# A two-layer encoder with seven-product gate and up matrices: the first output block added up in PSUM, with other banks for the products

## The diff under test

The kernel does the same matmuls in the same order. Product 2 (A12 B21) is now accumulated by TensorE onto product 0 (A11 B11) in the same PSUM bank, after ScalarE has copied product 0 to `first_p`; VectorE's addition for the first output block is gone, once for each of the 72 sets of seven products. For the gate, ScalarE now reads that sum from PSUM when it applies Silu. The seven products use banks 0, 1, 0, 2, 1, 2, 0 (gate) and 3, 4, 3, 6, 4, 6, 7 (up) instead of three banks in turn. Bank 4 is also a bank of `down`, so two waits are new: before product 0 of every set TensorE waits until VectorE has added all downs issued so far to `y`, and before the first down of a block it waits until two output blocks of the last pair are done. The wait for ScalarE's copy comes before product 2 instead of product 3.

```diff
--- before.py
+++ after.py
@@ -183,10 +183,11 @@
 PRODUCTS7 = (("A11", "B11"), ("S2", "T2"), ("A12", "B21"), ("S3", "T3"), ("S1", "T1"), ("A22", "T4"), ("S4", "B22"))
 PAIR_UNIT = {"B11": (0, 0), "B21": (0, 1), "T3": (1, 0), "B22": (1, 1), "T1": (2, 0), "T2": (2, 1), "T4": (3, 0)}
 
-PAIR_BANKS = ((0, 1, 2), (3, 6, 7))
-
-
-PAIR_OUT = ((2, 2, 0, 1), (4, 5, 1, 0), (5, 6, 0, 0), (6, 7, 1, 1))
+
+PAIR_BANKS = ((0, 1, 0, 2, 1, 2, 0), (3, 4, 3, 6, 4, 6, 7))
+
+PAIR_OUT = ((0, 0, 1), (4, 1, 0), (5, 0, 0), (6, 1, 1))
+PAIR_STEP = (2, 4, 5, 6)
 
 SUM_STEPS = [(1, "h"), (1, "l"), (1, "s"), (3, "h"), (3, "l"), (3, "s"), (1, "p"), (2, "h"),
              (2, "l"), (2, "s"), (3, "p"), (2, "p"), (4, "h"), (4, "l"), (4, "s"), (4, "p")]
@@ -226,6 +227,7 @@
         self.q = {}
         self.d = {}
         self.pairs = {}
+        self.rows_before = []
         self.lat, self.lat_turn = {}, {}
         self.up_start, self.up_end, self.out_start, self.out_end = [], [], [], []
         self.freed = {}
@@ -311,6 +313,7 @@
 
         m, u = len(s.pairs), UNIT["pair", b, c, g, 0]
         s.pairs[b, c, g] = m
+        s.rows_before.append(len(s.d))
         for i in range(7):
             s.weights(until=u + (0, 2, 2, 2, 2, 3, 3)[i])
             s.add(2.08, "pair", b, c, g, i, m)
@@ -1104,11 +1107,11 @@
 
         @block.tensor
         def _(pe):
-            def mm3(out, a, m, start, stop):
-
-                pe.matmul(out, a[0], m[0], start=start, stop=False)
-                pe.matmul(out, a[0], m[1], start=False, stop=False)
-                return pe.matmul(out, a[1], m[0], start=False, stop=stop)
+            def mm3(out, a, m, start, stop, onto=False):
+
+                pe.matmul(out, a[0], m[0], start=start, stop=False, skip_group_check=onto)
+                pe.matmul(out, a[0], m[1], start=False, stop=False, skip_group_check=onto)
+                return pe.matmul(out, a[1], m[0], start=False, stop=stop, skip_group_check=onto)
 
             def keep_busy(bank, count, by=ident):
 
@@ -1153,22 +1156,24 @@
             def winograd(b, c, g, i, m):
                 u, (a, w) = UNIT["pair", b, c, g, 0], PRODUCTS7[i]
                 unit_, column = PAIR_UNIT[w]
+                no = m // 2
                 if i == 0:
 
-                    pe.wait_ge(pair_done if g else gate_done, 4 * (m // 2))
+                    pe.wait_ge(pair_done if g else gate_done, 4 * no)
+                    pe.wait_ge(y_done, work.rows_before[m])
                 pe.wait_ge(w_split, u + (1, 3, 3, 3, 3, 4, 4)[i])
                 if a[0] == "S":
                     pe.wait_ge(sum_step, 16 * FFNS.index(b) + SUMS_READY[int(a[1])])
 
-                if i == 3:
+                if i == 2:
                     pe.wait_ge(pair_first, m + 1)
-                elif i == 5 and g:
-                    pe.wait_ge(pair_done, 4 * (m // 2) + 1)
-                elif i >= 4:
-                    pe.wait_ge(pair_sum, 7 * m + i - 3)
+                elif i in (4, 5):
+                    pe.wait_ge(pair_sum, 6 * m + i - 3)
+                elif i == 6 and g == 0:
+                    pe.wait_ge(gate_done, 4 * no + 1)
                 for k in range(4):
-                    mm = mm3(ps[:, PAIR_BANKS[g][i % 3], 0:HALF], unit(u + unit_, column * WIDE + k * P, P),
-                             [input_block(a, j, k) for j in range(2)], k == 0, k == 3)
+                    mm = mm3(ps[:, PAIR_BANKS[g][i], 0:HALF], unit(u + unit_, column * WIDE + k * P, P),
+                             [input_block(a, j, k) for j in range(2)], k == 0 and i != 2, k == 3, i == 2)
                 mm.then_inc(pair_full, 1)
 
             def down(b, n, t, h, j, d):
@@ -1204,6 +1209,9 @@
                         if n == 0:
                             pe.wait_ge(up_done, work.q[b, k, t // 3] + 1)
                         elif k % 2 == 0:
+                            if t == 0 and k == 0:
+
+                                pe.wait_ge(pair_done, 4 * (work.pairs[b, c0 + nc_ - 2, 1] // 2) + 2)
                             pe.wait_ge(pair_done, 4 * (work.pairs[b, c0 + k, 1] // 2) + (3 if t == 0 else 4))
                     if SUBS[b] == "ffn":
                         src, w = both(hid, k, toks(t)), unit(row_unit(b, c0 + k, h), k % 2 * WIDE, WIDE)
@@ -1464,22 +1472,26 @@
                                ).then_inc(h_hi, 1)
 
             def winograd(b, c, g, i, m):
-                no = m // 2
+                no, bank = m // 2, ps[:, PAIR_BANKS[g][i], 0:HALF]
                 if i == 0:
                     act.wait_ge(pair_full, 7 * m + 1)
                     if m > 0:
-                        act.wait_ge(pair_sum, 7 * m)
-                    act.activation(first_p[:, :], ps[:, PAIR_BANKS[g][0], 0:HALF], ACT.Copy).then_inc(pair_first, 1)
-                elif i in (2, 4, 5, 6):
-                    o = (2, 4, 5, 6).index(i)
-                    _, n, chunk, half = PAIR_OUT[o]
-                    if g == 0:
-                        act.wait_ge(pair_sum, 7 * m + n)
+                        act.wait_ge(pair_sum, 6 * m)
+                    act.activation(first_p[:, :], bank, ACT.Copy).then_inc(pair_first, 1)
+                elif i in PAIR_STEP and g == 0:
+                    o = PAIR_STEP.index(i)
+                    if o == 0:
+                        act.wait_ge(pair_full, 7 * m + 3)
+                        act.wait_ge(pair_prod, 4 * no)
+                        act.activation(gates[0], bank, ACT.Silu).then_inc(gate_done, 1)
+                    else:
+                        act.wait_ge(pair_sum, 6 * m + PAIR_OUT[o][0])
                         act.activation(gates[o], gates[o], ACT.Silu).then_inc(gate_done, 1)
-                    else:
-                        act.wait_ge(pair_prod, 4 * no + o + 1)
-                        act.activation(hid[:, 0, hid_chunk(c) + chunk, cols(half)], ps[:, PAIR_BANKS[1][i % 3], 0:HALF],
-                                       ACT.Copy).then_inc(pair_hi, 1)
+                elif i in PAIR_STEP:
+                    o = PAIR_STEP.index(i)
+                    _, chunk, half = PAIR_OUT[o]
+                    act.wait_ge(pair_prod, 4 * no + o + 1)
+                    act.activation(hid[:, 0, hid_chunk(c) + chunk, cols(half)], bank, ACT.Copy).then_inc(pair_hi, 1)
 
             def block_sum(b, n):
                 i, part = SUM_STEPS[n]
@@ -1747,64 +1759,61 @@
                                   ALU.subtract).then_inc(up_done, 1)
 
             def winograd(b, c, g, i, m):
-                no = m // 2
-
-                def bank(k):
-                    return ps[:, PAIR_BANKS[g][k % 3], 0:HALF]
+                no, bank = m // 2, ps[:, PAIR_BANKS[g][i], 0:HALF]
 
                 def summed(out, other):
 
-                    dve.tensor_tensor(out, bank(i), other[:, :], ALU.add).then_inc(pair_sum, 1)
-
-                def out_of(o):
-
-                    return bank(PAIR_OUT[o][0]) if g else gates[o]
+                    dve.tensor_tensor(out, bank, other[:, :], ALU.add).then_inc(pair_sum, 1)
 
                 def times_gate(o):
-                    if g:
-                        dve.wait_ge(pair_sum, 7 * m + PAIR_OUT[o][1])
-                        dve.wait_ge(gate_done, 4 * no + o + 1)
-                        dve.tensor_tensor(out_of(o), gates[o], out_of(o), ALU.mult).then_inc(pair_prod, 1)
+
+                    if o > 0:
+                        dve.wait_ge(pair_sum, 6 * m + PAIR_OUT[o][0])
+                    dve.wait_ge(gate_done, 4 * no + o + 1)
+                    dve.tensor_tensor(bank, gates[o], bank, ALU.mult).then_inc(pair_prod, 1)
 
                 def low(o):
-                    if g:
-                        _, _, chunk, half = PAIR_OUT[o]
-                        at_ = hid_chunk(c) + chunk
-                        dve.wait_ge(pair_hi, 4 * no + o + 1)
-                        dve.tensor_tensor(hid[:, 1, at_, cols(half)], out_of(o), hid[:, 0, at_, cols(half)].bitcast(F32),
-                                          ALU.subtract).then_inc(pair_done, 1)
-
-                if i == 6:
+
+                    _, chunk, half = PAIR_OUT[o]
+                    at_ = hid_chunk(c) + chunk
+                    dve.wait_ge(pair_hi, 4 * no + o + 1)
+                    dve.tensor_tensor(hid[:, 1, at_, cols(half)], ps[:, PAIR_BANKS[1][PAIR_STEP[o]], 0:HALF],
+                                      hid[:, 0, at_, cols(half)].bitcast(F32), ALU.subtract).then_inc(pair_done, 1)
+
+                if g and i == 6:
                     low(2)
                 if i > 0:
                     dve.wait_ge(pair_full, 7 * m + i + 1)
                 if i == 1:
                     dve.wait_ge(pair_first, m + 1)
                     summed(r_sum[:, :], first_p)
-                elif i == 2:
-                    if g == 0:
-
-                        dve.wait_ge(pair_prod, 4 * no)
-                    summed(out_of(0), first_p)
+                elif i == 2 and g:
                     times_gate(0)
                 elif i == 3:
```

(69 more changed lines are left out.)

## The program it belongs to

```python
def rms_norm(x, g):
    xf = x.astype(jnp.float32)
    y = xf * lax.rsqrt(jnp.mean(xf * xf, axis=-1, keepdims=True) + NORM_EPS)
    return (y * g.astype(jnp.float32)).astype(x.dtype)

def swiglu(x, w_gate, w_up, w_down):
    return (jax.nn.silu(x @ w_gate) * (x @ w_up)) @ w_down

def encoder_layer(x, ffn1, mix_pre_g, mixer_fn, mixer_params, mix_post_g, ffn2):
    pre1, wg1, wu1, wd1, post1 = ffn1
    x = x + FFN_RESIDUAL_WEIGHT * rms_norm(swiglu(rms_norm(x, pre1), wg1, wu1, wd1), post1)
    x = x + rms_norm(mixer_fn(rms_norm(x, mix_pre_g), *mixer_params), mix_post_g)
    pre2, wg2, wu2, wd2, post2 = ffn2
    x = x + FFN_RESIDUAL_WEIGHT * rms_norm(swiglu(rms_norm(x, pre2), wg2, wu2, wd2), post2)
    return x
```

## The kernel as it stood

| what | value |
|---|---|
| time, median of 3 runs | 2707.74 us (2707.21 to 2708.25) |
| span of the profiled execution | 2705.6 us |
| TensorE matmuls busy | 2659.2 us, x14476 |
| VectorE busy | 1400.8 us (52%), x2546 |
| ScalarE busy | 951.9 us (35%), x1580 |
| GpSimd busy | 1575.1 us (58%), x852 |
| granted TensorE clock | 9 tenths or more of full speed in each of the 40 slices |
| longest groups of waits of TensorE | 10.1 us and 8.4 us (turns between sub-blocks), 4.2 us (`y` at L1834) |

### One profiled run, no edit

The page is one execution under the profiler, slowest core; times in us unless marked ns, Lnnn a source line. Parts: engine busy times, 40 slices in busy tenths (PEclk is TensorE's granted clock), DMA queues, the critical chain, the costliest instruction groups (busy, mean ns, idle before and its releaser), DMA issues.

```text
span 2705.6 us, 36753 instructions
## 1 busy us (share of the span) xinstructions
PE 2659.2 (98%) x14476; PEld 2477.3 (92%) x14476; DVE 1400.8 (52%) x2546; ACT 951.9 (35%) x1580; POOL 1575.1 (58%) x852
## 2 busy tenths in 40 slices
PE   8999999999999999999999999999999999999998
PEld 8899999899879899999899999998899798999998
DVE  5643333679866543333764333337766576433335
ACT  4232332444343232232432322244344342323323
POOL 2576866768443585686536865684211325767665
PEclk9999999999999999999999999999999999999999
DMA  3222221323313121222321221241001222222213
GB/s 134 78 71 65 77 83 58 109 96 99 120 55 115 59 77 55 70 78 78 133 86 63 78 78 55 71 140 68 11 23 32 71 85 72 71 71 77 80 55 125
DMA packets 61946, 211.01 MB, mean 78 GB/s; under 512 B 8016, under 2 KB 11600, under 8 KB 61776
## 3 DMA queue, kind: packets, MB, share of 16 engines
q1 hardware_dynamic: 54384, 185.95, 20.8%
q10 hardware_dynamic: 7392, 22.71, 2.2%
HBM read 193.62 MB, written 12.58 MB: 76 GB/s over the span
## 4 chain that ended last, share of the span: by engine, by line
PE 84%; DVE 11%; issue 2%; ACT 1%; POOL 1%; DMA 1%; ACTq 0%; SPq 0%; DVEq 0%; POOLq 0%
PE ps L1109 27%; PE ps L1111 27%; PE ps L1110 27%; DVE raw_sum L1822 2%; DVE sum L1822 1%; DVE y L1829 1%; DVE x L1840 1%; PE ps L1226 1%; PE ps L1383 1%; DVE y L1846 1%; DVE ps L1962 1%; PE ps L1240 1%; DVE pair L1720 1%; POOL pacc L1096 0%; DVE xn L1893 0%
## 5 line engine op out<-in xcount | busy, mean ns | idle before, releaser
L1056 POOL TENSOR_TENSOR w_lo<-w_stage,w_hi 128x1024 fp32r<-128x1024 f32 (+1 forms) x455 | 1018.6, 2267 | 589.7 <-ACT w_hi L1445 583.6
L1109 PE MATMUL ps<-xn,w_hi 128*128 128x384 f32 x1920 | 644.3, 336 | 2.5 <-issue 1.6
L1110 PE MATMUL ps<-xn,w_hi 128*128 128x384 f32 x1920 | 642.5, 335 | 0.0
L1111 PE MATMUL ps<-xn,w_lo 128*128 128x384 f32 x1920 | 642.1, 334 | 0.0
L1445 ACT ACTIVATE w_hi<-w_stage 128x1024 fp32r<-128x1024 f32 (+1 forms) x455 | 436.4, 983 | 98.1 <-POOL w_stage L1067 54.7
L1109 PE MATMUL ps<-w_hi,hid 128*128 128x512 f32 x1056 | 412.7, 391 | 4.9 <-DVE y L1834 3.4
L1111 PE MATMUL ps<-w_hi,hid 128*128 128x512 f32 x1056 | 411.5, 390 | 0.0
L1110 PE MATMUL ps<-w_lo,hid 128*128 128x512 f32 x1056 | 411.3, 390 | 0.0
L1829 DVE TENSOR_TENSOR y<-y,ps 128x512 f32<-128x512 f32 x276 | 188.4, 686 | 343.6 <-PE ps L1111 343.3
L1109 PEld LDWEIGHTS ps<-xn,w_hi 128*128 128x128 f32 x1920 | 360.8, 188 | 5.8 <-issue 5.1
L1110 PEld LDWEIGHTS ps<-xn,w_hi 128*128 128x128 f32 x1920 | 360.8, 188 | 0.8
(11 more groups left out here) (219 smaller groups left out, 3872.1 us busy)
## 6 DMA issues: line engine op xcount, KB each, us to landing
w_stage<-weights SPq DMA_DIRECT2D x311, 512.0 KB, 3.7
x_kept<-x ACTq DMA_DIRECT2D x18, 512.0 KB, 2.6
x<-x_kept ACTq DMA_DIRECT2D x18, 512.0 KB, 7.6
g_pre<-rows SPq DMA_DIRECT2D x7, 512.0 KB, 5.4
spread_w<-spread_in SPq DMA_DIRECT2D x6, 576.0 KB, 6.5
late_spread_w<-spread_in SPq DMA_DIRECT2D x6, 576.0 KB, 6.5
x<-x_in SPq DMA_DIRECT2D x6, 512.0 KB, 8.1
g_post<-rows SPq DMA_DIRECT2D x6, 512.0 KB, 5.5
```

The source lines that it names most:

```text
L1056: pool.tensor_tensor(w_lo[:, s, 0:n], w_stage[:, s, 0:n], w_hi[:, s, 0:n].bitcast(F32), ALU.subtract).then_inc(w_split, 1)
L1109: pe.matmul(out, a[0], m[0], start=start, stop=False)
L1110: pe.matmul(out, a[0], m[1], start=False, stop=False)
L1111: return pe.matmul(out, a[1], m[0], start=False, stop=stop)
```

## Forecast, written ahead of the run

TensorE, its matmuls busy 98% of the span, was taken as the bound. Twenty delays of 1.03 to about 1.1 us (20.6 to 22 us), other terms 0, gave 2707.7 plus 21, 2729 us, range 2725 to 2732.5.

## Timing with the edit

Run time went up by 0.79%.

| kernel | time, median | range | ratio to before, 95% interval |
|---|---|---|---|
| before | 2707.99 us | 2707.21 to 2711.08 | |
| after | 2729.34 us | 2728.07 to 2729.52 | 1.0079 [1.0065, 1.0094] |

The account below looks back on a forecast made before the run.

Parts of the forecast that it names:

- TensorE sets the time and had no gap between downs and products: Where the change acts, TensorE's matmuls were said to be busy 98% of the span, the next product following 353.14 at 353.37.
- The size of one stall, 1.03 us, and about 1.1 us with the slower first matmul: Product 0 after the last down, waiting for VectorE's addition to y, was to start near 354.40 instead of 353.37.
- Twenty places, five in each of four SwiGLU blocks: Wherever pair products follow downs, the new wait was to delay TensorE, 20 times, 20.6 to 22 us in all.
- VectorE's 40 us of relief count for nothing: The 72 removed VectorE sums of 0.56 us, each after 1.52 us idle, were said to be off the path: 0 us.
- The earlier wait for ScalarE's copy is free: Before product 2, the copy of product 0 was said to have one whole product, 2.08 us, to finish: 0 us.
- The wait before the first down costs nothing: Before a block's first down, the result waited for was said to be ready about 0.2 us early: 0 us.
- No later wait absorbs the stalls: TensorE was said to have no later weight wait absorbing the 20 delays; otherwise near 2707 us, within 0.2% given chance 0.03.

## Afterwards

### Why the prediction was right

The prediction was 2729 us, and 2729.34 us was measured. The main cause of the loss is the new wait of TensorE, before the first product of gate, until VectorE has added the last down matrix product to `y`. With that wait alone put into the kernel before, it took 2728.94 us against 2707.46 us. With the wait asking for one addition fewer, the changed kernel took 2707.13 us. That the forecast came within 0.4 us is partly luck: the measured ratio leaves 17.6 to 25.5 us for the loss, and the terms found in the trace add up to 22.4 us, 21.2 us for the stalls and 1.2 us for the wait before the first down.

- **TensorE sets the time and had no gap between downs and products.** Right. Before, the first product matmul started 0.23 us after the last down matmul; after, 1.21 us.
- **The size of one stall, 1.03 us, and about 1.1 us with the slower first matmul.** Right: 0.98 us of later start and 0.08 us of a slower first matmul, 1.06 us. The hand-over from VectorE to TensorE was taken as 0.14 us from another place of the trace and was 0.10 us here.
- **Twenty places, five in each of four SwiGLU blocks.** Right: the timeline has 20 stalls of 0.82 to 0.83 us listed idle time, and 20 x 1.06 is 21.2 us of the 21.35 us measured.
- **VectorE's 40 us of relief count for nothing.** Right. With everything of the change kept and only the wait confined to the products of up, the kernel took 2707.31 us against 2707.46 us. With one VectorE addition more in each of the 72 sets of products, 33.5 us of work, the kernel before took 2707.53 us against 2707.99 us.
- **The earlier wait for ScalarE's copy is free, since the copy has a whole product to finish.** Right, and wide: one copy takes 0.49 us, and product 2 could start 2.25 us after the last matmul of product 0. With the copy done four times (2.06 us) the changed kernel lost 30.05 us, the kernel before nothing.
- **The wait before the first down costs nothing, since its result is ready about 0.2 us before it is needed.** Right in its effect on the time, not quite in size. The result is ready near that early, but the hand-over to TensorE takes it all (0.26 us where this wait binds): at 16 places the first matmul of the first down takes 0.30 us to the next instead of 0.23 us, 1.2 us in all, which the sum put at 0. Asking for one output block more made the wait cost 9 us (2717.39 us against 2708.42 us).
- **No later wait absorbs the stalls**, the way in which the time could have stayed at 2707 us. Right: with the last addition made 0.48 us later at 16 of the 20 places, the loss against the kernel before rose from 21.35 us to 28.3 us, 6.9 us more, and 16 x 0.47 us are 7.5 us.

What made this change easy to size is that the bounding engine ran without gaps there, so that the two timelines could be laid side by side and the new order read off them.

### What to carry to other kernels

When a buffer gets a second user, the wait for its first user should count the last use of that very buffer and stand before the first instruction that writes it; here one addition less in the count, or seven products later in the list, was the difference between 21 us and nothing. Before an engine other than the bounding one is relieved, check whether it idles before the work that is taken away: VectorE idled 1.52 us before each of these 72 additions. Work that must share such an engine with short hand-overs is better spread, one long operation between two of them, than moved to the next free place. In this kernel VectorE's sums of input blocks compete with its short copies out of PSUM, for which TensorE waits: one sum moved behind the first down matrix product saved 0.5 us of TensorE's time by the trace, the same sums spread out saved 2.3 us, and the kernel before took 2705.73 us with them against 2709.04 us.

A wait that is met just before it is needed should be counted as a small cost, not as nothing: here 0.07 us at each of 16 places.

### What the runs showed of the hardware

**Listed idle time understates a stall of TensorE.** The listed idle time starts at the modelled end of the last matmul, which overlaps the next one when nothing waits. A stall listed with 0.83 us cost 1.06 us, and one listed with 0.16 us cost 0.41 us (0.50 instead of 0.17 us to the next start, then 0.25 instead of 0.17 us). So 72 stalls listed as 11.7 us in all cost 30 us; the distance between starts is what counts.

**Two waits in a row for the same count hand over later than one.** At four places, the kernel with the accumulation asks for the second output block of VectorE and then for the third; with the first of the two waits raised, it asks for the third twice. TensorE and VectorE, with one wait for the third block and then with two:

```profile
153.90 0.47 PE L1112 MATMUL ps<-w_hi,hid 128*128 128x512 f32 x1 [0.38 <-DVE hid L1781]
...
152.55 1.21 DVE L1781 TENSOR_TENSOR hid<-ps,hid 128x384 fp32r<-128x384 f32 x2
```

```profile
154.31 0.47 PE L1112 MATMUL ps<-w_hi,hid 128*128 128x512 f32 x1 [0.49 <-DVE hid L1781]
...
152.84 1.21 DVE L1781 TENSOR_TENSOR hid<-ps,hid 128x384 fp32r<-128x384 f32 x2
```

The matmul starts 0.14 us after VectorE's end with one such wait and 0.26 us after it with two; at all four places it is 0.14 to 0.15 us against 0.26 to 0.30 us. Whether the 0.26 us at the other 16 places, where a wait that is already met follows, has the same cause was not tested.

**An addition of VectorE with both inputs in SBUF can take twice as long beside GpSimd.** In one kernel, in which a sum of input blocks was moved behind the first down matrix product, the same 128x1536 addition takes 1.75 us in one place and up to 3.86 us in another. VectorE and GpSimd there:

```profile
96.19 2.73 DVE L1832 TENSOR_TENSOR sum<-raw_sum,sum 128x1536 fp32r<-128x1536 f32 x1
114.16 1.75 DVE L1832 TENSOR_TENSOR raw_sum<-raw_sum 128x1536 f32<-128x1536 f32 x1
...
96.03 1.28 POOL L1067 TENSOR_TENSOR w_stage<-w_stage 128x512 f32<-128x512 f32 x1
97.39 2.67 POOL L1069 TENSOR_TENSOR w_stage<-w_stage 128x512 f32<-128x512 f32 x1
```

At 96.19 GpSimd was in an operation that ended at 97.31; if the addition began its work only then and took its usual 1.75 us, it would end at 99.06, and it ended at 98.92. GpSimd's next operation, usually 1.29 us, was listed from 97.39 and ended at 100.06, 1.14 us after VectorE's. The addition at 114.16 met no GpSimd operation and took 1.75 us. The Trainium skill, SBUF — State Buffer, section "SBUF: two separate sides", says that a VectorE operation with two SBUF inputs and a GpSimd operation that reads SBUF exclude each other for the length of the instruction. These rows agree. It made the moved sum about 1 us longer (2.73 instead of 1.75 us), which is one likely reason why moving it brought so little.

**TensorE can go on adding to a bank that another engine has just read.** In each set of seven products, the third accumulates on the first after ScalarE's copy, with no cost that the times show: with the new wait confined to the products of up, the kernel took 2707.31 us against 2707.46 us. The Trainium skill, PSUM — Partial Sum Buffer, section "The four PSUM rules", says that a synchronised read of a partial sum is allowed in the middle of an accumulation; the runs agree.
